# A limit of three rows in flight for the first 64 rows of an expert gather

### Which function is being tuned?

```python
e = (i1 * PEER_NKEYS + i2).reshape(TOK_BLOCK, PEER_HEADS * K)
gate = jax.nn.softmax(best_s, axis=-1).reshape(TOK_BLOCK, PEER_HEADS * K)
u = expert_u[e]
act = jax.nn.gelu(jnp.einsum('td,ted->te', xb, u), approximate=False)
coef = (gate * act.astype(jnp.float32)).astype(xb.dtype)
return jnp.einsum('te,ted->td', coef, expert_v[e])
```

### What was edited?

Before it issues rows 3 to 63, GpSimd waits until the row issued three earlier has landed. Rows 0 to 2, and all from 64 on, are issued as before.

```diff
+IN_FLIGHT = 3
...
                 tt, c = b // 4, BSEL * (b % 4) + r
                 j, before = gather_row(b, which, r)
+                n = ROW[b, which, r]
+                if IN_FLIGHT <= n < 2 * BSEL:
+                    j_, before_ = SLOT_AT[n - IN_FLIGHT]
+                    pool.wait_ge(row_loaded[j_], 16 * (before_ + 1))
+                    pool.sem_inc(slot_seen, 1)
                 if before:
                     pool.wait_ge(slot_free[j], before)
                     pool.sem_inc(slot_seen, 1)
```

### What does the profiler show before the change?

One profiled execution on the slowest core, in us unless ns is written; L12 is line 12 of the kernel. 1 busy time (PEld: TensorE's weight loads), 2 busy tenths in 40 slices (PEclk: granted clock), 3 DMA queues, 4 the chain that ended last, 5 costly groups with the idle time before them and its releaser, 6 DMA issues.

```text
span 1727.8 us, 25120 instructions
## 1 busy us (share of the span) xinstructions
PE 1396.4 (81%) x9336; PEld 1082.8 (63%) x9336; DVE 1196.0 (69%) x2184; ACT 567.1 (33%) x985; POOL 600.0 (35%) x620
## 2 busy tenths in 40 slices
PE   8999999986999997888998894865656666666675
PEld 7889999986999997788887883322212222222221
DVE  5556764496775446778877499967677778686555
ACT  6555653357564344531144113211111111111111
POOL 8100000000000000000000057777777777777774
PEclk9999999998999998996999997988898878888789
DMA  7344655543554543320034389999999999999997
GB/s 241 119 146 123 190 175 176 165 134 122 162 180 162 179 146 111 109 74 3 27 103 150 115 325 399 397 370 379 370 385 378 380 385 381 378 385 369 366 376 309
DMA packets 206243, 407.92 MB, mean 236 GB/s; under 512 B 10626, under 2 KB 136876, under 8 KB 206140
## 3 DMA queue, kind: packets, MB, share of 16 engines
q0 software_dynamic: 74096, 269.52, 40.7%
q1 hardware_dynamic: 131884, 136.54, 24.5%
q10 hardware_dynamic: 160, 0.53, 0.1%
HBM read 405.49 MB, written 1.05 MB: 235 GB/s over the span
## 4 chain that ended last, share of the span: by engine, by line
PE 45%; POOL 28%; DVE 11%; issue 11%; ACT 3%; DMA 1%; POOLq 1%; DVEq 0%; SPq 0%; ACTq 0%
PE bank L1878 12%; PE bank L1879 12%; PE bank L1880 12%; POOL arena L769 10%; POOL wring L769 9%; POOL h_raw L769 4%; POOL xT L769 2%; PE bank L2113 2%; POOL sq L769 2%; DVE arena L1484 1%; PE bank L2069 1%; DVE w_d_low L1204 1%; PE bank L1863 1%; PE bank L2277 1%; DMA h_raw<-in_expert_u_dram,eidx 1%
## 5 line engine op out<-in xcount | busy, mean ns | idle before, releaser
L769 POOL DMA_INDIRECT arena<-in_expert_u_dram,eidx x99 | 103.0, 1040 | 681.0 <-DVEq L1718 651.1
L1204 DVE TENSOR_TENSOR w_a_low<-wring,w_a_high 128x1024 fp32r<-128x1024 f32 x184 | 225.2, 1226 | 130.1 <-ACT w_a_high L810 128.1
L810 ACT ACTIVATE w_a_high<-wring 128x1024 fp32r<-128x1024 f32 x184 | 193.0, 1051 | 147.0 <-PE bank L1880 145.5
L1878 PE MATMUL bank<-h_high,w_a_high 128*128 128x256 f32 x768 | 219.5, 286 | 7.9 <-DVE h_low L1212 7.3
L2277 PE MATMUL bank<-arena 128*128 128x512 f32 x272 | 161.3, 743 | 75.1 <-DMA arena<-in_expert_v_dram,eidx 67.3
L1879 PE MATMUL bank<-h_low,w_a_high 128*128 128x256 f32 x768 | 216.7, 282 | 0.0
L1880 PE MATMUL bank<-h_high,w_a_low 128*128 128x256 f32 x768 | 216.5, 282 | 0.0
L1143 ACT ACTIVATE arena<-ident,arena 128x128 f32<-128x128 f32 x190 | 70.4, 397 | 407.3 <-PE bank L2277 363.6
L2277 PE MATMUL bank<-wring,arena 128*128 128x512 f32 x248 | 140.9, 714 | 72.5 <-DMA wring<-in_expert_v_dram,eidx 71.8
L2277 PEld LDWEIGHTS bank<-arena 128*128 128x128 f32 x272 | 61.1, 238 | 175.0 <-issue 145.2
L1738 DVE CUSTOM_DVE_ANT_0 arena<-arena 128x1024 f32<-128x1024 f32 x99 | 121.3, 1226 | 63.5 <-DMA arena<-in_expert_u_dram,eidx 60.3
(11 more groups left out here) (393 smaller groups left out, 3297.2 us busy)
## 6 DMA issues: line engine op xcount, KB each, us to landing
wring<-in_mlp_w_dram SPq DMA_DIRECT2D x64, 1024.0 KB, 5.3
wring<-in_w_in_dram SPq DMA_DIRECT2D x19, 1024.0 KB, 5.1
wring<-in_sb_w_qkv_dram SPq DMA_DIRECT2D x12, 1024.0 KB, 5.8
wring<-in_rg_w_in_dram SPq DMA_DIRECT2D x8, 1024.0 KB, 5.3
wring<-in_w_q_dram SPq DMA_DIRECT2D x8, 1024.0 KB, 5.3
wring<-in_sb_w_o_dram SPq DMA_DIRECT2D x4, 1024.0 KB, 5.2
wring<-in_rg_w_o_dram SPq DMA_DIRECT2D x4, 1024.0 KB, 5.0
wring<-in_w_o_dram SPq DMA_DIRECT2D x4, 1024.0 KB, 5.5
```

What stands on the lines that cost most here:

```text
L769: g.indirect_dma_start(out=grow(j), out_offset=None, in_=(expert_u, expert_v)[which][0], in_offset=bass.IndirectOffsetOnAxis(ap=eidx[:, tt ...
L810: a.activation(unit(n, 0), raw_unit(n), ACT.Copy).then_inc(w_high, 1)
L1204: v.tensor_tensor(unit(n, 1), raw_unit(n), unit(n, 0).bitcast(F32), ALU.subtract).then_inc(w_split, 1)
L1878: mm(dst, left[0], right[0], start=first, stop=False)
```

### What were the times without the change?

| | |
|---|---|
| time, median of 3 runs | 1740.63 us (1736.71 to 1741.17) |
| profiled execution, its own time | 1729.63 us |
| its span | 1727.8 us |
| busy: TensorE, VectorE, GpSimd, ScalarE | 1396.4, 1196.0, 600.0, 567.1 us |
| bytes of the software queue (the gather) | 269.52 MB of 407.92 MB |
| first gather row starts | 1000.86 us |

### Faster or slower?

New time over old: 1.0242, so slower.

The change made the kernel slower: 1780.26 us in the median of 10 runs, against 1737.54 us for 10 runs of the kernel before. The ratio is 1.0242, with a 95% interval of 1.0211 to 1.0273; the medians are 42.7 us apart. The profiled execution took 1773.73 us, against 1729.63 us before.

The account below looks back on a forecast made before the run. GpSimd was taken to set the pace at the start of the gather; 7 us lost up to row 32 and 9 us up to row 64, about 16, trimmed to 14 us, gave 1755 us, between 1741 and 1772.

Parts of the forecast that it names:

- what a row costs: Start of the gather, three rows in flight: 4.8 us from start to landing, so 1.6 us a row.
- The landing: Limited rows' time from start to landing: 4.2 us at best, taken as 4.8 us with three in flight.
- The wake-up: GpSimd's restart after the wait for a landing: at 4.2 us a row costs 1.4 us, with it some 1.5.
- the median time to landing of 6.4 us: Median over the whole run before the change; at it a limited row would cost 2.1 us.
- The sum, rows 0 to 31: Row 9 lands at 1023.1 us, row 29 32 us later at 1055, releasing row 32: 7 us lost.
- Rows 32 to 63: Limited gather from row 32 to row 64: 1.60 us a row instead of 1.33, another 9 us lost.
- The delay of row 64: Chain after row 64 runs mostly through GpSimd's gather, so its delay should reach the end nearly whole.
- the 2 us taken off: After the limited rows GpSimd may run ahead into a drained DMA queue: about 16 us becomes 14 us.
- VectorE's 6 us of waits: GpSimd's waits at rows 24 and 25, 1.60 and 4.54 us, for VectorE's dots; they hide part of the delay.
- The rival: Later gather bound by DMA engines, three rows keep them busy; time stays at 1740 us; within 0.3%: chance 0.19.

### Why was the prediction wrong?

It forecast 1755 us, between 1741 and 1772; measured were 1780.26 us. The direction and the mechanism were right; the loss was about three times the one forecast.

**Main cause of the outcome.** With at most three rows (indirect DMAs of 512 KB that GpSimd issues) in flight the gather becomes a closed loop: each new row waits for an old one to land, so the time to landing sets the pace. A row lands about 5.4 us after its start, GpSimd needs 0.9 us to start the next one after that landing (the wake-up), and three rows share those 6.3 us, 2.1 us each. Without the limit the first 64 rows cost 1.41 us each (90.16 us); with it, 2.10 us (134.54 us). That is 44.4 us in the trace and 42.7 us between the measured medians. When the limit was set to 13, with the same waits, the time did not change (ratio 1.000); at 4 it was 19 to 25 us slower, at 1 it was 241 us. Limiting rows 32 to 63 alone cost 25 us.

**The step that failed: what a row costs.** The prediction took 4.8 us for three rows, 1.6 us a row, from a shortest time to landing of 4.2 us. Two terms in it were too small.

- The landing: 5.4 us with three in flight instead of 4.8. The 0.6 us more, shared by three, are 0.2 us a row. With one row in flight it was 4.5 us, so 4.2 was near a lone row's time, and the prediction's 0.6 us on top for the company of two others was too little: it was 0.9 us on top of 4.5.
- The wake-up: the prediction allowed about 0.1 us a row for it in words, and left it out of the 1.6. The chain of waits shows 0.89 us between a landing and the start of the released row, of which 0.76 us is issue ahead of the gather. In the steady gather a row follows the one before at 0.30 us, because its wait was met long before. Under the limit the whole 0.9 us is in the loop, 0.3 us a row.

Together 0.5 us a row, the difference of 2.1 and 1.6. The prediction also had 2.1 us a row at hand, from the median time to landing of 6.4 us, and set it aside. That this is the measured figure is chance: its 6.4 us are too long for three rows in flight, and the wake-up is not in it.

**The sum, rows 0 to 31** (rows are counted from 0 as GpSimd issues them). The prediction took row 9 to land at 1023.1 us in both kernels, since the transfers ahead of it are the same. With the change it started at 1022.89 instead of 1012.22 us and landed 5.43 us later, at 1028.3. The bytes ahead are the same, but they no longer follow each other closely: between 1000 and 1050 us the DMA engines moved 278 GB/s instead of 370. From that landing to the start of row 32 it took 42 us instead of the 32 forecast. Row 32 started at 1070.29 instead of 1048.37 us, 21.9 us later against the 7 forecast; 0.9 us of this is the later start of the first row.

**Rows 32 to 63.** 66.0 us instead of 42.65: 23.4 us lost against 9 forecast, by the same 2.06 us a row instead of 1.6.

**What was right.** The delay of row 64 reached the end nearly whole: from row 64 on the kernel needed 635.7 us, and 636.8 before. Of the 2 us taken off, for GpSimd running ahead into a drained queue, nothing can be told from this, since the executions with other limits needed 625 to 643 us for the same rows. VectorE's 6 us of waits did hide a part of the loss: a landing, and no longer VectorE, ended GpSimd's wait before row 25.

**The rival.** The prediction gave a chance of 0.19 to no change: the later gather is bound by the DMA engines, three rows keep them busy, and the delay is only queueing that goes away. Between 1050 and 1100 us the engines were busy for 0.78 of the time at 261 GB/s, against a share of 1.03 and 406 GB/s without the limit. Three rows did not fill them. That the later gather leaves the DMA engines little idle time is so: they were busy for 0.99 of the stretch from 1300 to 1400 us in both kernels. This fits with a delay that is not made up, but no run tests it.

**A lone row.** The Trainium skill, "DMA: Bandwidth & Descriptors", section "Anatomy of one DMA — SWDGE (gpsimd) path", gives a DMA issued from GpSimd a fixed 2.0 us and its bytes at 436 GB/s on top; an estimate from that page is 3.2 us for a row of 512 KB. The trace is above it: a lone row landed in 4.5 us, 1.3 us more. GpSimd's own instruction, 0.94 us or more, lies inside the 4.5 us; whether it makes the difference no run here shows.

### What carries over to other kernels?

A limit on transfers in flight is a closed loop: one transfer costs (time from start to landing plus the issuer's wake-up) divided by the limit. Compare that with the pace without the limit; here four rows (1.78 us each) were still too few for a pace of 1.41 us, and thirteen cost nothing; no limit between them was run. Take the time to landing from rows with few others in flight, not from the shortest one of a busy run, and count the wake-up from the landing to the next start, which a steady trace hides because its waits are met early.

### What had not been expected of the hardware

- The start of a gather on GpSimd after a wait that is met late comes 0.8 to 0.9 us after the landing, against 0.30 us after the end of the row before when the wait was met early; the same instructions stood in both cases.
- A 512 KB indirect row lands in 4.5 us alone, in 5.4 us among three, in 5.8 us among four and in 7.4 to 8.3 us without a limit, while the row's cost falls from 5.36 to 2.10, 1.78 and 1.41 us: over this range more rows in flight meant a later landing of each and a higher rate of all.
